# Half of nine projections unsplit, wider products for one unit, another order at the end, first tiles in halves

### What is the reference?

```python
h = x @ w_in
...
o_a = group_norm(retention(...)) * silu(ra_z)
o_b = rms_norm(gated_delta_net(...)) * silu(gd_z)
o_c = nsa(...) * silu(ns_z)
g_a, g_b, g_c = split(sigmoid(merge), 3)
mixed = g_a * (o_a @ w_br_a) + g_b * (o_b @ w_br_b) + g_c * (o_c @ w_br_c)
sub = mixed @ w_out
ple = sigmoid(x @ w_ple_gate) * (p_i @ w_ple)
return layer_norm(ALPHA * x + sub + ple, ln_g, ln_b)
```

### Which lines change?

- `WHOLE`: of nine own projections, the parts 1 and 3 of four are computed from the weights as they are loaded, as one product in full float32 instead of three in fp32r. Their splits on ScalarE and VectorE are left out; the last x tile is loaded once more, unsplit (`x_whole`).
- The unit `vs` multiplies the high part of x with the high and the low part of the weights in one product of 2 x 160 columns, then the low part of x with the high part of the weights. Each tile has a group of its own, and VectorE adds the two column blocks (`vsum`).
- `JOBS` replaces `OWN_JOBS`: `pg`, `ple`, `br` and `out` may stand in any order, and the counters of freed banks follow.
- The x tiles of the first half are loaded and split in two pieces each.
- TensorE runs seven products on zeros at the start (`warm`).
- The event lists of TensorE, ScalarE, VectorE and the DMA queue are new.

```diff
+WARM_UP = 7
-HALF_UNITS = ("rv0 gk0 gk1 vs gv0 gv1 rk0 cc kk rk1 rv1".split(),
+HALF_UNITS = ("rv0 gk0 gk1 vs gv0 kk gv1 rk0 cc rk1 rv1".split(),
-OWN_JOBS = "rq nq rz gz nz pg0 pg1 m0 m1 m3 m2 m4 m5".split()
+JOBS = "nq rq gz rz nz m3 m2 m0 m1 m4 m5 br00 br01 br10 br11 pg0 ple0 pg1 ple1 br20 br21 out0 out1".split()
+WHOLE = {n: "13" for n in ("rz", "gz", "nz", "m0", "m1", "m2", "m3", "pg0", "pg1")}
...
+def x_part(half, piece):
+
+    return slice(0, KD) if half else slice(KD // 2 * piece, KD // 2 * piece + KD // 2)
...
+        w_both = sb("w_both", 2, 4, HALF_UNIT, dt=F32R)
+        w_hi, w_lo = w_both[:, 0], w_both[:, 1]
...
-                    sp.dma_start(x_raw[:, t], io["x_t"][:, HT * half + t]).then_inc(x_loaded[t], 16)
+                    ks = x_part(half, piece)
+                    sp.dma_start(x_raw[:, t, ks], io["x_t"][:, HT * half + t, ks]).then_inc((x_second if piece else x_loaded)[t], 16)
...
+                elif kind == "x_whole":
+
+                    sp.wait_ge(a_full, A_AT["V", NT - 1] + 1)
+                    sp.dma_start(x_whole, io["x_t"][:, NT - 1]).then_inc(x_whole_loaded, 16)
...
+                if kind == "warm":
+
+                    pe.wait_ge(zeroed, 1)
+                    for n in range(WARM_UP):
+                        mm(bank_t[:], g_state[:, 0], flat(g_state), start=True, stop=True)
...
+                    if not shared(g) and whole(u):
+
+                        pe.wait_ge(x_whole_loaded, 16)
+                        pe.wait_ge(own_loaded[slot_of(u)], 16 * (u // RING + 1))
+                        raw = ring_slot(w_raw, x_raw, u).rearrange("p (k n) -> p k n", n=HS)
...
+                    if name == "vs":
+
+                        both = w_both[:, :, 2 * (u % 2):2 * (u % 2) + 2].rearrange("p c s (k n) -> p c (s k) n", n=UC)
+                        for k in range(4 * j, 4 * j + 4):
+                            mm(bank[:, 0:2 * NVS].rearrange("p (c n) -> p c n", c=2), x_hi[:, what, k], both[:, :, k, 0:NVS],
+                               start=k == 0, stop=False, skip_group_check=True)
+                            last = mm(bank[:, 0:NVS], x_lo[:, what, k], hi[:, k, 0:NVS], start=False, stop=k == KD - 1, skip_group_check=True)
...
+                    elif whole(u):
+                        for k in range(2):
+                            last = mm(bank, x_whole[:, 2 * j + k], raw[:, k], start=j == 0 and k == 0, stop=j == len(us) - 1 and k == 1,
+                                      skip_group_check=True)
...
+                if kind == "vsum":
+                    half, t = ev[1:]
+                    g = group_number("vs", half, t)
+                    dve.wait_ge(acc_full, g + 1)
+                    dve.tensor_reduce(vs[:, HT * half + t], acc_bank(g)[:, 0:2 * NVS].rearrange("p (c n) -> p n c", c=2),
+                                      AX_X, ALU.add).then_inc(vs_ready, 1)
```

More of the change, by code:

```diff
@@ L88, in unit_groups, with to_vector @@
             u = len(units) - 1
[L89 to L108, removed]
+            whats = 1 if name == "vw" or (name == "kk" and half == 0) else HT if name == "vs" else 2
+            groups += [(name, half, b, (u,) * (2 if name == "vs" else 4)) for b in range(whats)]
+    for name in JOBS:
+        if name[:2] == "br":
+            own("br", (int(name[2]), int(name[3])), name, 2)
+        elif name[:3] in ("ple", "out"):
+            own(name[:3], int(name[3]), name, 1 if name[0] == "p" else 4)
+        else:
+            own(name, 0, name, 4)
+    return units, halves, groups
+UNITS, HALVES, GROUPS = unit_groups()
 NU = len(UNITS)
 OWN_FIRST = ((0, 1), (2, 3), (4, 5, 6))
+def to_vector(g):
+    return GROUPS[g][0] in ("br", "ple", "out")
+FREED = [sum(to_vector(e) == to_vector(g) for e in range(g + 1)) for g in range(len(GROUPS))]
 def shared(g):
@@ L127, with whole @@
             OWN_PART[_u] = (_g, _used, _ends)
+def whole(j):
+    name, part = HALVES[j].split(".")
+    return part in WHOLE.get(name, "")
+def x_part(half, piece):
+    return slice(0, KD) if half else slice(KD // 2 * piece, KD // 2 * piece + KD // 2)
 def slot_of(j):
@@ L144 @@
[L144 to L147, removed]
+    warm p16 turn.0.0 p4 turn.0.1 p5 turn.0.2 p4 turn.0.3 p9 knT.0.0 p1 knT.0.1 p1 knT.0.2 p1 knT.0.3 p2 Dc.0 E.0 p1 G.0
@@ L148 @@
+    npT.2.1 ns2.2.1 npT.2.2 npT.3.0 noT.0 p1 npT.3.1 npT.3.2 ns2.3.0 p3 ns2.3.2 p1 ns2.3.1 p1 npT.4.0 npT.4.1 p1 npT.4.2 p1
+    npT.5.0 p1 npT.5.1 npT.5.2 p1 no2.1 npT.6.0 p5 npT.6.1 npT.6.2 noT.1 oT.1 no2.2 npT.7.0 npT.7.1 noT.2 npT.7.2 p1 no2.3 p1
+    noT.3 p2 oT.2 p13 mT.0 p2 mT.1 p7
 """
 ACT_ORDER = """
-    split.0.0 xs.0.0 split.0.1 xs.0.1 xs.0.2 xs.0.3 split.1.0 split.1.1 p2 split.2.0 p1 split.2.1 silu.0.0 p1 turn.0.0 silu.0.1
-    p1 turn.0.1 split.3.0 split.3.1 silu.0.2 p1 turn.0.2 silu.0.3 split.4.0 p1 turn.0.3 split.4.1 p1 kstd.0 prepB.0 split.5.0 p1
@@ L153 @@
[L153 to L161, removed]
@@ L170 @@
-    own_split.60 no2.2 npT.6.0 own_split.61 npT.7.1 npT.7.0 own_split.62 npT.6.2 npT.7.2 own_split.63 own_split.64 no2.3
-    own_split.65 oT.2 own_split.66 own_split.67 own_split.68 own_split.69 mT.0 own_split.70 mT.1 own_split.71 own_split.72
-    own_split.73
+    split.0.0 xs.0.0.0 xs.0.0.1 split.0.1 xs.0.1.0 xs.0.1.1 xs.0.2.0 xs.0.2.1 xs.0.3.0 xs.0.3.1 split.1.0 split.1.1 p2 split.2.0
+    p1 split.2.1 silu.0.0 p1 turn.0.0 silu.0.1 p1 turn.0.1 split.3.0 split.3.1 silu.0.2 p1 turn.0.2 split.4.0 p1 silu.0.3 p1
@@ new lines @@
+    split.4.1 turn.0.3 p1 kstd.0 p2 split.5.0 split.5.1 prepB.0 knT.0.0 knT.0.1 p1 knT.0.2 knT.0.3 split.6.0 Dc.0 split.6.1 E.0
+    silu.0.4 p1 split.7.0 silu.0.5 split.7.1 E.1 p1 E.2 silu.0.6 E.3 p1 split.8.0 silu.0.7 split.8.1 p3 split.9.0 split.9.1 p2
+    split.10.0 split.10.1 p1 split.11.0 split.11.1 p2 xs.1.0.0 xs.1.1.0 xs.1.2.0 xs.1.3.0 p1 Z.0.0 Z.1.0 Z.2.0 Z.3.0 Z.0.1 Z.1.1
+    Z.2.1 V.0 Z.3.1 p1 V.1 split.12.0 split.12.1 p1 V.2 silu.1.0 p1 silu.1.1 split.13.0 split.13.1 p1 V.3 turn.1.0 turn.1.1 p1
@@ new lines @@
+    silu.1.2 turn.1.2 split.14.0 p1 silu.1.3 p1 split.14.1 turn.1.3 p1 kstd.1 p2 split.15.0 split.15.1 prepB.1 knT.1.0 knT.1.1
+    p1 knT.1.2 knT.1.3 Dc.1 split.16.0 E.4 silu.1.4 p1 split.16.1 silu.1.5 E.5 p1 silu.1.6 split.17.0 silu.1.7 split.17.1 p1 E.6
+    E.7 p1 E.8 split.18.0 split.18.1 p2 nh.0 split.19.0 RkT.1 split.19.1 p1 nh.1 p1 split.20.0 p1 split.20.1 p1 split.21.0 p1
+    split.21.1 p1 RkT.0 p1 Z.4.0 Z.5.0 split.22.0 vwT split.22.1 Z.6.0 Z.7.0 Z.4.1 Z.5.1 Z.6.1 split.23.0 V.4 Z.7.1 split.23.1
@@ new lines @@
+    own_split.36 npT.2.2 npT.3.0 own_split.37 nexp.4 own_split.38 nexp.5 p1 own_split.39 own_split.40 own_split.41 npT.3.1
+    npT.3.2 own_split.42 npT.4.0 own_split.43 npT.4.1 p1 own_split.44 npT.4.2 npT.5.0 own_split.45 npT.5.1 npT.5.2 own_split.46
+    nexp.6 nexp.7 own_split.47 p1 own_split.48 own_split.49 no2.1 npT.6.0 own_split.50 npT.6.1 own_split.51 npT.6.2 oT.1
+    own_split.52 no2.2 npT.7.0 npT.7.1 npT.7.2 own_split.54 no2.3 oT.2 own_split.56 own_split.57 p1 own_split.59 own_split.61
@@ L173 @@
+    own_split.62 p1 own_split.63 own_split.64 own_split.65 own_split.66 mT.0 own_split.67 own_split.68 mT.1 own_split.69
+    own_split.70 own_split.71 own_split.72 own_split.73
 """
 DVE_ORDER = """
-    start split.0.0 xs.0.0 split.0.1 xs.0.1 xs.0.2 xs.0.3 split.1.0 split.1.1 split.2.0 conv.0.0 split.2.1 conv.0.1 conv.0.2
-    split.3.0 split.3.1 conv.0.3 split.4.0 knorm.0 split.4.1 prepA.0 knorm2.0 prepC.0 split.5.0 conv.0.4 split.5.1 conv.0.5 G.0
-    turn.0.4 prepD.0 split.6.0 conv.0.6 split.6.1 G.1 turn.0.5 conv.0.7 G.2 turn.0.6 split.7.0 split.7.1 G.3 turn.0.7 rot.0.0.0
@@ L179 @@
[L179 to L187, removed]
@@ L197 @@
-    own_split.63 own_split.64 noT.3 p2 oT.2 own_split.65 own_split.66 own_split.67 p1 own_split.68 p1 mT.0 own_split.69
-    own_split.70 mT.1 own_split.71 own_split.72 p1 own_split.73 p1
+    start split.0.0 xs.0.0.0 xs.0.0.1 split.0.1 xs.0.1.0 xs.0.1.1 xs.0.2.0 xs.0.2.1 xs.0.3.0 xs.0.3.1 split.1.0 split.1.1
+    split.2.0 conv.0.0 split.2.1 conv.0.1 conv.0.2 split.3.0 split.3.1 conv.0.3 vsum.0.0 vsum.0.1 split.4.0 split.4.1 vsum.0.2
+    knorm.0 vsum.0.3 knorm2.0 prepA.0 split.5.0 split.5.1 prepC.0 conv.0.4 split.6.0 split.6.1 conv.0.5 G.0 turn.0.4 prepD.0
@@ new lines @@
+    split.7.0 G.1 conv.0.6 split.7.1 G.2 turn.0.5 turn.0.6 conv.0.7 G.3 split.8.0 split.8.1 turn.0.7 rot.0.0.0 subst.0.0
+    subst.0.1 split.9.0 split.9.1 subst.0.2 subst.0.3 subst.0.4 split.10.0 split.10.1 rot.0.0.1 subst.0.5 subst.0.6 subst.0.7
+    split.11.0 split.11.1 rot.0.1.0 RS.0.0 xs.1.0.0 xs.1.1.0 rot.0.1.1 xs.1.2.0 xs.1.3.0 RS.0.1 U.0.0 W.0.0 U.1.0 W.1.0 U.2.0
+    W.2.0 U.3.0 W.3.0 U.0.1 U.1.1 U.2.1 S.0 U.3.1 KS.1 S.1 split.12.0 KS.2 split.12.1 conv.1.0 S.2 conv.1.1 KS.3 split.13.0
@@ new lines @@
+    split.13.1 S.3 conv.1.2 conv.1.3 vsum.1.0 vsum.1.1 split.14.0 split.14.1 vsum.1.2 knorm.1 vsum.1.3 knorm2.1 prepA.1
+    split.15.0 split.15.1 prepC.1 conv.1.4 conv.1.5 split.16.0 turn.1.4 split.16.1 G.4 turn.1.5 conv.1.6 conv.1.7 turn.1.6 G.5
```

(94 more changed lines are left out.)

98 lines of the change are left out of this document (44 added, 54 removed).

### What does the profiler show before the change?

The page is one execution under the profiler, slowest core; times in us unless marked ns, Lnnn a source line. Parts: engine busy times, 40 slices in busy tenths (PEclk is TensorE's granted clock), DMA queues, the critical chain, the costliest instruction groups (busy, mean ns, idle before and its releaser), DMA issues.

```text
span 574.5 us, 8677 instructions; the slowest of 8 cores (562.8 to 574.5 us)
## 1 busy us (share of the span) xinstructions
PE 517.3 (90%) x3349; PEld 443.4 (77%) x3349; DVE 407.8 (71%) x755; ACT 292.4 (51%) x415; POOL 87.7 (15%) x103
## 2 busy tenths in 40 slices
PE   2989989988989999989999999897998899999885
PEld 2969867967978989867899899895885566767663
DVE  3355999378915376898669925359988999868984
ACT  4344636323233244746423332347686599999441
POOL 2000070400512002071045330003001100000000
PEclk9999999988999999998999999999997999999979
DMA  8492222237460222220454540449675879437550
GB/s 254 84 296 75 74 74 74 45 105 190 117 188 2 74 73 73 76 74 12 123 134 155 147 110 2 132 168 323 219 281 167 286 236 320 134 109 243 191 183 38
DMA packets 46921, 81.29 MB, mean 141 GB/s; under 512 B 26912, under 2 KB 27936, under 8 KB 46496
## 3 DMA queue, kind: packets, MB, share of 16 engines
q1 hardware_dynamic: 46880, 80.73, 45.9%
HBM read 77.57 MB, written 3.15 MB: 140 GB/s over the span
## 4 chain that ended last, share of the span: by engine, by line
PE 42%; DVE 23%; issue 18%; ACT 9%; DMA 6%; POOL 2%; SPq 0%; DVEq 0%
PE acc L721 11%; PE acc L723 10%; PE acc L722 10%; DVE w_lo_sb L1305 4%; DMA w_raw_sb<-units 3%; DVE steps_sb L1399 3%; DVE steps_sb L1397 3%; DMA x_raw_sb<-x_t 2%; ACT w_hi_sb L1132 2%; DVE x_lo_sb L1305 2%; ACT area_sb L1224 2%; PE bank_t L744 2%; DVE mg_sb L1327 2%; PE bank_a L1008 1%; POOL rot_tmp_sb L664 1%
## 5 line engine op out<-in xcount | busy, mean ns | idle before, releaser
L1305 DVE TENSOR_TENSOR w_lo_sb<-w_raw_sb,w_hi_sb 128x1024 fp32r<-128x1024 f32 x90 | 113.8, 1279 | 48.9 <-ACT w_hi_sb L1132 48.1
L721 PE MATMUL acc<-w_hi_sb,x_hi_sb 128*128 128x256 f32 (+2 forms) x378 | 118.8, 314 | 17.1 <-DVE x_lo_sb L1296 12.2
L1132 ACT ACTIVATE w_hi_sb<-w_raw_sb 128x1024 fp32r<-128x1024 f32 x90 | 94.0, 1056 | 68.8 <-DMA w_raw_sb<-units 58.0
L722 PE MATMUL acc<-w_lo_sb,x_hi_sb 128*128 128x256 f32 (+2 forms) x378 | 115.0, 304 | 0.0
L723 PE MATMUL acc<-w_hi_sb,x_lo_sb 128*128 128x256 f32 (+2 forms) x378 | 114.8, 304 | 0.0
L721 PEld LDWEIGHTS acc<-w_hi_sb,x_hi_sb 128*128 128x128 f32 x378 | 74.4, 197 | 24.0 <-issue 14.1
L721 PE MATMUL acc<-x_hi_sb,w_hi_sb 128*128 128x512 f32 (+2 forms) x224 | 89.1, 398 | 0.0
L723 PE MATMUL acc<-x_hi_sb,w_lo_sb 128*128 128x512 f32 (+2 forms) x224 | 84.0, 375 | 0.0
L722 PE MATMUL acc<-x_lo_sb,w_hi_sb 128*128 128x512 f32 (+2 forms) x224 | 83.7, 374 | 0.0
L722 PEld LDWEIGHTS acc<-w_lo_sb,x_hi_sb 128*128 128x128 f32 x378 | 74.5, 197 | 2.6 <-issue 0.5
L723 PEld LDWEIGHTS acc<-w_hi_sb,x_lo_sb 128*128 128x128 f32 x378 | 74.4, 197 | 2.6
(11 more groups left out here) (315 smaller groups left out, 860.6 us busy)
## 6 DMA issues: line engine op xcount, KB each, us to landing
w_raw_sb<-units SPq DMA_DIRECT2D x48, 512.0 KB, 5.2
w_raw_sb<-halves SPq DMA_DIRECT2D x42, 512.0 KB, 4.7
x_raw_sb<-halves SPq DMA_DIRECT2D x32, 512.0 KB, 4.8
x_raw_sb<-x_t SPq DMA_DIRECT2D x8, 512.0 KB, 7.0
w_sb<-w SPq DMA_DIRECT2D x2, 1024.0 KB, 6.4
nsa_dram<-stage_sb SPq DMA_DIRECT2D x4, 256.0 KB, 4.2
kv_c_sb<-nsa_dram SPq DMA_DIRECT2D x16, 64.0 KB, 4.0
inv_dram<-steps_sb SPq DMA_DIRECT2D x4, 256.0 KB, 3.4
```

The lines of the kernel that those rows point to most:

```text
L721: mm(dst, left_hi, right_hi, start=first, stop=False, skip_group_check=True)
L722: mm(dst, left_hi, right_lo, start=False, stop=False, skip_group_check=True)
L1132: act.activation(w_h, w_r, ACT.Copy).then_inc(w_hi_done, 1)
L1305: dve.tensor_tensor(w_l, w_r, w_h.bitcast(F32), ALU.subtract).then_inc(w_split, 1)
```

### How long did it take before?

| | before |
|---|---|
| median of 3 runs | 574.82 us (573.36 to 576.53) |
| the profiled execution's own time | 576.33 us |
| its span, slowest core | 574.5 us (cores 562.8 to 574.5) |
| TensorE busy | 517.3 us (90%), 3349 instructions |
| VectorE busy | 407.8 us (71%) |
| ScalarE busy | 292.4 us (51%) |
| GpSimd busy | 87.7 us (15%) |
| VectorE L1305, weight low parts | 90 of 1279 ns |
| ScalarE L1132, weight high parts | 90 of 1056 ns |

### Did it help?

Run time went down by 2.6%.

The new kernel takes 560.62 us (median of 5 runs) against 574.82 before, a ratio of 0.9738 with a 95% interval of 0.9709 to 0.9768: 15.0 us less by the ratio (13 to 17). The forecast was 563 us, range 553 to 573. (One of the five runs took 613.41 us with a lower clock on most cores; the ratio leaves it out.)

A forecast was written before the change was run, and what follows sets the result against it. TensorE was taken to bound the kernel, busy 517.3 of 574.5 us. The terms 4.5 + 3 + 5.5 + 1 made 14 us, taken as 12 because gains are partly waited away: 563 us, range 553 to 573.

The forecast's parts named there:

- the wide unit: 160-column unit: three 160-column products become one of 320 and one of 160, 64 times; 5.4 us saved, counted as 4.5.
- the start: First products on TensorE: warming up gives back 2.2 us, and with the first x tile in halves together 3 us.
- the unsplit halves: Own projections: full precision adds 6.5 us to TensorE, spared splits bring back about 12 us of gaps; net 5.5.
- the order of the last groups: Gate projections between the branch products, where TensorE waited for the split attention output (2.7 us at one place): about 1 us.
- The rival: Gaps after 360 us belong to the attention chain, not the splits; 6.5 us come on top, new waits eat the rest: 577.

### Why the time came out as forecast, and the sum did not

The kernel went from 574.82 to 560.62 us, where 563 was forecast. The direction and the bound were right: TensorE sets the pace, and what the change gives is the closing of its gaps. Of the four terms of the sum, the wide unit and the start were too large, the unsplit halves, the main one, too small, and the order of the last groups was never measured by itself. That the total came within 3 us is partly luck.

**The main cause** is the sparing of ScalarE and VectorE by the unsplit halves, together with event lists that can use it. With all halves split again, and all else new, the kernel lost 12.6 of the 15.0 us, and TensorE waited for the splits and for the work of the branches that stands behind them in VectorE's list (3.3 and 2.6 us for splits, 3.0 and 2.4 for that work on its slowest core). With the unsplit halves alone in the old kernel only 2.4 us were gained, and with the new lists but none of the other parts nothing at all (1.0 us slower, within the noise). So neither part explains the gain; they are worth much more together than apart. The new lists were laid for the kernel with the unsplit halves; whether other lists with all halves split would be as fast was not tried.

| TensorE, 370 to 540 us, medians of eight cores | idle | mean clock |
|---|---|---|
| kernel before | 17.9 us | 0.974 |
| new lists, none of the other parts | 17.1 us | 0.975 |
| new kernel with all halves split again | 16.6 us | 0.969 |
| old kernel with the unsplit halves alone | 11.9 us | 0.985 |
| new kernel without full precision's price | 10.0 us | 1.00 |
| new kernel | 7.2 us | 1.00 |

(Idle is 170 less the busy time of the window of each core; the clock is the mean of the eight. The window is the same time and not quite the same work in each kernel.)

**The unsplit halves** were put at 12 us of gaps closed less 6.5 us of longer products, a net of 5.5. The price was right by the records: 0.86 us for one 512-column product in full precision against 0.68 for three split ones, 36 times. The Trainium skill (FP8 and Floating Point Precision, "TensorE Precision Notes") says that true FP32 takes four passes; worked out as four times the 0.227 us of one product that is an estimate of 0.91 us, a little more than the 0.86 that the trace shows. The gaps were about right too: 10.7 us less idle time in the window. What the sum lacked is the step behind the gaps, the clock: a gap cost its own length and then a stretch of slower products. In the kernel before, on the slowest core, TensorE is busy 1.83 of the 4 us from 432 on, and from 436 to 444 us it is busy again but mostly at the lower of the two levels (1.2 instead of 2.4 GHz):

```profile
428.00:432.00 4.00, 4.00 (x30) 3.62 (x29) 2.49 (x5) 3.46 (x4) 0.00 (x0) 1.00 0.93 361
432.00:436.00 4.00, 1.83 (x11) 1.22 (x8) 3.65 (x9) 3.94 (x6) 0.00 (x0) 0.98 0.48 153
436.00:440.00 4.00, 3.44 (x8) 2.77 (x9) 4.00 (x5) 1.25 (x1) 0.00 (x0) 0.50 0.33 124
440.00:444.00 4.00, 4.00 (x13) 3.11 (x13) 2.37 (x7) 1.92 (x3) 1.69 (x1) 0.66 0.59 165
444.00:448.00 4.00, 3.79 (x18) 2.80 (x17) 4.00 (x5) 2.47 (x3) 0.21 (x1) 1.00 0.90 250
```

A mean clock of 0.974 over 170 us is at most 4.4 us of lost work (some of it fell into idle time); in the new kernel it is 1.00 in this window on all eight cores. Gaps and clock together are at most 15.1 us, less the price of 6.5, and that is 8.6 us in this window where 5.5 were forecast. A cleaner comparison is that with the kernel that has the new lists and all halves split, as the two do the same work behind the last product of the shared projections: from there to TensorE's end it takes 186.9 us split and 174.0 unsplit, its idle time is 19.8 and 7.5 us (medians of the eight cores), and the mean clock is 0.971 and 1.00. So the idle time fell by 12.3 us, which the forecast had as 12, the clock gave at most 5.4, and the price took 6.5; that makes 11.2 of the 12.9 us, and the rest isn't assigned. The Trainium skill (TensorE: Matmul & The Clock Gate, "What's actually happening") says that the default state is throttled and that activity releases the throttle; the trace agrees, with 0.50 behind the stretch with gaps and 1.00 again from 444 to 448 us. By this rule the forecast should have counted the clock in this stage as it did at the start.

**The price in the time.** Computed as three products from high parts left in the slots, with no split, the halves made the kernel 3.2 us faster than the new one, not 6.5. About half of the price (the uncertainty of the difference is 2.7 us) is hidden by other waits: TensorE's idle time rose from 7.2 to 10.0 us in the window. The forecast took all of it.

**The 160-column unit** was put at 4.5 us. The records bear out the price (0.335 us for three products before, 0.26 for the new pair, 64 times 0.075 is 4.8), but with the wide product taken apart again the kernel was only 2.4 us slower (0.3 to 4.4). The term was sized on TensorE alone and about half of it was waited away; the forecast had taken off only a sixth. It rested on TensorE hardly idling between 60 and 360 us, where it in fact idles 14.5 us in the kernel before, 17.8 in the new one and 14.1 with the wide product taken apart (medians of the eight cores): the wider products were swapped in part for idle time.

**The start** was put at 3 us and gave about 1. The warm-up did what it should: products of 256 columns followed one another by 0.12 us from the second on, where they had needed 0.22 until 15.6 us. But the earlier start runs into the loads: on the slowest core TensorE then waits 2.91 us for the second half of the first weights (0.4 to 2.6 us on six of the other seven), whose copy on ScalarE stood idle 2.86 us for the load, and from 15.2 to 18.6 us the products are 0.21 us apart again. The step that failed is that a gain ahead of a load was counted as if the load came with it. The first product of the next unit starts only 1.0 us earlier (24.3 to 23.3, medians). Wide unit and start together measured 3.4 us, with all halves split, and the unit 2.4 by itself, which leaves the same 1.0 for the start.

**The order of the last groups** was put at 1 us, from one wait of 2.7 us for the split attention output. That wait is gone in the new kernel. The new lists by themselves brought nothing; moving ten parts back to the front of the branch products cost 22.7 us, most of it in a wait for ScalarE that the move itself made (9.6 us on core 0) and in the clock behind it (0.82 from 490 to 530 us there). So the term of 1 us is neither shown nor refuted, and how the share of the lists divides between the free order and the other places in them stays open.

So the forecast of the time is close because errors cancel: 4.5 + 3 + 5.5 + 1 was 14, and measured were 3.4 for unit and start, and 11.6 for halves and lists together (15.0 less 3.4), for which 6.5 had been forecast. The rival, that the gaps belong to the attention chain and the price comes on top (577 us), fails: the gaps close in the same lists when the 18 halves are computed unsplit and nothing else is changed, from 16.6 to 7.2 us. Some gaps do stand in the work of the branches (5.4 us in that kernel), but they too went when the splits were taken out.

### What carries over to other kernels?

Where TensorE sets the pace but idles for operands that other engines prepare, count a gap with both its costs: its length, and what the clock takes behind it (here 10.7 us and at most 4.4); and look at whether a dearer product that needs no preparation removes the gap. Sparing an engine that works through a fixed list may pay little until the lists are laid anew around it: here 2.4 us in the old lists and 12.6 in the new. A price read from the records of one engine is the most that can be expected in the time, for a cost and for a gain: twice here about half of it got there (3.2 of 6.5 and 2.4 of 4.8 us), with intervals too wide to make a rule of it.
